# Two blocks on eight cores: more places for own-token weights and query tiles, and token spreading behind the first key scores

## What was changed

- Four more narrow blocks (10 to 13) get places in the region where later q and key products lie (narrow_beside). The ring has five slots, two of them in that same region; the last four blocks use only the first three. Blocks are issued from w_in2's block 5 on, and one unit earlier than before. Two waits guard the region (ScalarE for kk_sq, VectorE in decayed_keys).
- Nine query tiles have places beside the eight in turn. Four of them lie where the recurrence's last chunk has its factors, and are issued when its products of the levels, of u and of the output are done.
- The tokens are spread over partitions (four products and four copies) after the first key scores, and not between the query tiles.

```diff
-TILES_BESIDE = 5
+TILES_BESIDE = 9
-NARROW_HELD = 3
+NARROW_BESIDE = 14
+NARROW_HELD = 5
...
-for at in (5120, 10752, 15872, 12800, 17920, 28160)]
+for at in (5120, 10752, 15872, 12800, 28160, 23552, 26112, 20992, 30208, 17920)]
...
+        narrow_beside = [words(at, 1024) for at in (10752, 11776, 12800, 13824)]
-        narrow_ring = [words(at, 1024) for at in (5120, 6144, 9728)]
+        narrow_ring = [words(at, 1024) for at in (5120, 6144, 9728, 12800, 13824)]
...
         def narrow_slot(i):
-            return (i - NARROW_EARLY) % NARROW_HELD
+            return (i - NARROW_BESIDE) % NARROW_HELD if i < 32 else (0, 1, 2, 0)[i - 32]
+        def narrow_before(i):
+            held = [q for q in range(NARROW_BESIDE, i) if narrow_slot(q) == narrow_slot(i)]
+            return held[-1] if held else {17: 12, 18: 13}.get(i)
...
-                if i == NARROW_EARLY:
-                    sp.wait_ge(blk_mm, BLOCK0["w_in2"])
-                if i >= NARROW_EARLY + NARROW_HELD:
-                    sp.wait_ge(nar_mm, i - NARROW_HELD + 1)
+                if i < NARROW_BESIDE:
+                    sp.dma_start(narrow_beside[i - NARROW_EARLY], A["w_narrow"][i]).then_inc(beside_in, 16)
+                    return
+                if narrow_before(i) is not None:
+                    sp.wait_ge(nar_mm, narrow_before(i) + 1)
                 sp.dma_start(narrow_ring[narrow_slot(i)], A["w_narrow"][i]).then_inc(nar_in[narrow_slot(i)], 16)
...
-                    if name == "w_in2" and k in (7, 11, 15):
-                        load_narrow(NARROW_EARLY + (k - 7) // 4)
-                    if name == "w_in2" and k % 2 and k >= 29:
-                        load_narrow(k - 16)
-                        load_narrow(k - 15)
-            for i in range(UNITS["w_in2"] * 2 - 15, NARROW):
+                    if name == "w_in2" and k == 5:
+                        sp.wait_ge(blk_mm, BLOCK0["w_in2"])
+                    if name == "w_in2" and k % 2 and 5 <= k < 19:
+                        load_narrow(NARROW_EARLY + (k - 5) // 2)
+                    if name == "w_in2" and k % 2 and k >= 31:
+                        for i in {45: (31,), 47: (32,)}.get(k, (k - 14, k - 13)):
+                            load_narrow(i)
+            for i in range(33, NARROW):
                 load_narrow(i)
...
             sp.wait_ge(ym_ready, 1)
             load_tile(KD + 2)
-            load_tile(KD + 3)
+            load_tile(KD + 8)
...
             sp.wait_ge(att_pe, AFTER_PE["gate"])
+            load_tile(KD + 3)
+            sp.wait_ge(x_ready, 50)
             load_tile(KD + 4)
+            sp.wait_ge(u_ready, 5)
+            load_tile(KD + 5)
+            sp.wait_ge(ym_ready, 2)
+            load_tile(KD + 6)
+            load_tile(KD + 7)
...
+                    act.wait_ge(nar_mm, 12)
                     S_.activation(kk_sq, kk, ACT.Square).then_inc(sq_heads, 1)
...
             def decayed_keys():
+                v.wait_ge(nar_mm, 32)
...
             v.wait_ge(own_act, OWN_ACT["spread3"])
+            v.wait_ge(tile_mm, KD + TILES_BESIDE)
...
             for p in range(KD, KD + HALF):
                 query_tile(p)
-                if p == KD + TILES_BESIDE:
-                    pe.wait_ge(own_dve, OWN_DVE["normed"])
-                    spread_tokens(0)
-                    spread_tokens(1)
-                if p == KD + TILES_BESIDE + 1:
-                    spread_tokens(2)
-                    spread_tokens(3)
             query_tile(KD + HALF)
             turn_queries(0)
             query_tile(KD + HALF + 1)
             key_scores(0)
+            pe.wait_ge(own_dve, OWN_DVE["normed"])
+            for q in range(4):
+                spread_tokens(q)
```

More of the change, by code:

```diff
@@ L90 @@
 OWN_DVE = {step: n + 1 for n, step in enumerate(("copied", "gained", "turned", "mean", "rstd", "normed", "gate0", "gate1", "final", "final_mean", "out"))}
-OWN_ACT = {step: n + 1 for n, step in enumerate(("squares", "root", "spread", "spread1", "spread2", "spread3", "queries0", "turned0", "scores0", "gate0", "queries1", "turned1", "scores1", "gate1", "final_squares", "final_root"))}
-OWN_PE = {step: n + 1 for n, step in enumerate(("turned", "mean", "spread", "spread1", "spread2", "spread3", "turned0", "scores0", "turned1", "scores1", "final_mean"))}
+OWN_ACT = {step: n + 1 for n, step in enumerate(("squares", "root", "queries0", "turned0", "scores0", "spread", "spread1", "spread2", "spread3", "gate0", "queries1", "turned1", "scores1", "gate1", "final_squares", "final_root"))}
+OWN_PE = {step: n + 1 for n, step in enumerate(("turned", "mean", "turned0", "scores0", "spread", "spread1", "spread2", "spread3", "turned1", "scores1", "final_mean"))}
 AFTER_DVE = {step: n + 1 for n, step in enumerate(("means", "normed", "roped", "maxima", "probs", "bonus", "bonus_scaled", "gates"))}
@@ L129, in build @@
         ps = ctx.enter_context(nc.psum_tensor("ps", [P, 8, 512], F32))
-        tiles = [b[:, 2 * i * BLK:2 * (i + 1) * BLK] for b in (wring, hbuf, sring) for i in range(2)] + [xT[:, 0:2 * BLK]] + [arena[:, at:at + 2 * BLK] for at in (5120, 10752, 15872, 12800, 17920, 28160)]
+        tiles = [b[:, 2 * i * BLK:2 * (i + 1) * BLK] for b in (wring, hbuf, sring) for i in range(2)] + [xT[:, 0:2 * BLK]] + [arena[:, at:at + 2 * BLK] for at in (5120, 10752, 15872, 12800, 28160, 23552, 26112, 20992, 30208, 17920)]
         wv = wring[:, :].rearrange("p (s k n) -> p s k n", s=RING, k=HALF)
@@ L334, in build @@
         sel_in = sem("sel_in")
-        early_in = sem("narrow_early_in")
+        early_in, beside_in = sem("narrow_early_in"), sem("narrow_beside_in")
         nar_in = [sem(f"narrow_in{i}") for i in range(NARROW_HELD)]
@@ L371, in narrow_slot @@
         def narrow_slot(i):
-            return (i - NARROW_EARLY) % NARROW_HELD
+            return (i - NARROW_BESIDE) % NARROW_HELD if i < 32 else (0, 1, 2, 0)[i - 32]
+        def narrow_before(i):
+            held = [q for q in range(NARROW_BESIDE, i) if narrow_slot(q) == narrow_slot(i)]
+            return held[-1] if held else {17: 12, 18: 13}.get(i)
         def narrow_loads(slot, before=NARROW):
-            return len([i for i in range(NARROW_EARLY, before) if narrow_slot(i) == slot])
+            return len([i for i in range(NARROW_BESIDE, before) if narrow_slot(i) == slot])
         def tile_in(p):
@@ L381, in tile_in @@
             if k >= TILES_HELD:
-                return (w_arrived + nar_in)[k - TILES_HELD], 16 * (BLOCKS // RING if k < TILES_HELD + RING else narrow_loads(k - TILES_HELD - RING)) + 16
+                if k < TILES_HELD + NARROW_HELD:
+                    return nar_in[k - TILES_HELD], 16 * narrow_loads(k - TILES_HELD) + 16
+                return w_arrived[k - TILES_HELD - NARROW_HELD], 16 * BLOCKS // RING + 16
             times = len([q for q in range(p + 1) if tile_at(q) == k])
@@ L759, in _, with spread_copies @@
             S_.preload_act_table(ACT.Copy)
-            for q in range(4):
-                act.wait_ge(own_pe, OWN_PE["spread"] + q)
-                S_.activation(hb[:, 512 * q:512 * q + 512], ps[:, 2 + q % 2, :], ACT.Copy).then_inc(own_act, 1)
+            def spread_copies():
+                for q in range(4):
+                    act.wait_ge(own_pe, OWN_PE["spread"] + q)
+                    S_.activation(hb[:, 512 * q:512 * q + 512], ps[:, 2 + q % 2, :], ACT.Copy).then_inc(own_act, 1)
             def gelu(b):
@@ L769, in _ @@
                 act.wait_ge(tile_mm, KD + HALF * (h + 1))
+                act.wait_ge(own_dve, OWN_DVE["rstd"])
                 S_.activation(qtok[:, h], ps[:, 4 + h, 0:T], ACT.Copy, scale=g_y).then_inc(own_act, 1)
@@ L774, in _ @@
                 S_.activation(s1[:, 2 * h:2 * h + 2], ps[:, 6 + h, 0:T].rearrange("p (l n) -> p l n", n=P), ACT.Copy).then_inc(own_act, 1)
+                if h == 0:
+                    spread_copies()
                 if h == 1:
@@ L1721, in narrow @@
                     pe.wait_ge(ho_ready, 1)
-                if i >= NARROW_EARLY:
+                if i == NARROW_EARLY:
+                    pe.wait_ge(beside_in, 16 * (NARROW_BESIDE - NARROW_EARLY))
+                if i >= NARROW_BESIDE:
                     pe.wait_ge(nar_in[narrow_slot(i)], 16 * narrow_loads(narrow_slot(i), i + 1))
-                block = narrow_early[i] if i < NARROW_EARLY else narrow_ring[narrow_slot(i)]
+                block = (narrow_early + narrow_beside)[i] if i < NARROW_BESIDE else narrow_ring[narrow_slot(i)]
                 if i < 16:
```

## The program it belongs to

```python
def second_block(x, ...):
    h = rmsnorm(x, norm1_w)
    p = h @ w_in                                  # w_in2 and, for own tokens, w_narrow
    z_rwkv, q, k, v = jnp.split(p, IN_SPLITS, axis=-1)
    y_rwkv = rwkv7_bidir(z_rwkv, ...)
    y_attn = axial_gqa(q, k, v, ...)
    x = x + jnp.concatenate([y_rwkv, y_attn], axis=-1) @ w_out
    x = x + peer_ffn(rmsnorm(x, norm2_w), w_pq, sub_keys, u_tab, v_tab)
    return rmsnorm(x, normf_w)

def peer_ffn(h, w_pq, sub_keys, u_tab, v_tab):
    q = (h @ w_pq).reshape(T, 8, 2, 128)
    s = jnp.einsum('thpc,hpnc->thpn', q, sub_keys)
    # top 16 of each half's 128 scores, top 16 of their 256 sums: 16 experts per head
    act = gelu(sum over d of h * u_tab[expert]) * softmax(best)
    return sum over experts of act * v_tab[expert]
```

## Where the time went without the edit

| | before |
|---|---|
| median of three runs | 1658.21 us |
| profiled execution | 1656.35 us |
| span of its slowest core | 1654.5 us |
| cores' spans | 1637.2 to 1654.5 us |
| granted TensorE clock of the cores | 0.922 to 0.934 |
| PE / DVE / ACT busy | 88% / 56% / 41% |
| DMA mean | 215 GB/s |

### Its profile

The page is one execution under the profiler, slowest core; times in us unless marked ns, Lnnn a source line. Parts: engine busy times, 40 slices in busy tenths (PEclk is TensorE's granted clock), DMA queues, the critical chain, the costliest instruction groups (busy, mean ns, idle before and its releaser), DMA issues.

```text
span 1654.5 us, 34187 instructions; the slowest of 8 cores (1637.2 to 1654.5 us)
## 1 busy us (share of the span) xinstructions
PE 1461.5 (88%) x15070; PEld 1212.8 (73%) x15070; DVE 932.3 (56%) x1349; ACT 678.1 (41%) x968; POOL 124.7 (8%) x137
## 2 busy tenths in 40 slices
PE   7999999999999999999999999998998988823223
PEld 6888888888888888888888888886688867300000
DVE  5555686666565556644445544767767633254443
ACT  4444644455555555544434444466344423100000
POOL 0000000220000000000000000000000000034421
PEclk9999999999999999999999999999999987755555
DMA  6865554666666666666668876747760262799997
GB/s 206 264 200 178 168 165 155 215 202 195 203 204 203 197 201 203 201 207 198 202 230 260 257 235 201 233 165 252 249 209 3 92 231 104 280 322 344 336 343 284
DMA packets 83380, 355.64 MB, mean 215 GB/s; under 512 B 9248, under 2 KB 9632, under 8 KB 70560
## 3 DMA queue, kind: packets, MB, share of 16 engines
q1 hardware_dynamic: 72720, 282.12, 53.3%
q0 software_dynamic: 9216, 67.11, 11.8%
q10 hardware_dynamic: 1296, 4.21, 0.8%
HBM read 353.15 MB, written 0.26 MB: 214 GB/s over the span
## 4 chain that ended last, share of the span: by engine, by line
PE 79%; DMA 11%; DVE 6%; issue 2%; ACT 1%; POOL 1%; SPq 0%; POOLq 0%; ACTq 0%; DVEq 0%
PE ps L1574 21%; PE ps L1576 21%; PE ps L1575 21%; DMA arena<-in_u_tab,arena 5%; PE ps L1895 4%; DMA arena<-in_v_tab,arena 3%; PE ps L1821 2%; PE ps L1572 1%; DMA arena<-in_w_narrow 1%; DVE arena L1498 1%; DVE sring L844 1%; POOL arena L827 1%; PE ps L2040 1%; PE ps L1682 1%; DMA xT<-in_x 1%
## 5 line engine op out<-in xcount | busy, mean ns | idle before, releaser
L844 DVE TENSOR_TENSOR sring<-wring,sring 128x1024 bf16<-128x1024 f32 x418 | 510.8, 1227 | 463.4 <-ACT sring L511 462.7
L511 ACT ACTIVATE sring<-wring 128x1024 bf16<-128x1024 f32 x418 | 438.5, 1052 | 397.5 <-PE ps L1576 373.1
L1574 PE MATMUL ps<-hbuf,sring 128*128 128x256 bf16 x2064 | 562.9, 273 | 2.3 <-DVE aux L1194 1.3
L1576 PE MATMUL ps<-hbuf,sring 128*128 128x256 bf16 x2064 | 562.6, 273 | 0.0
L1575 PE MATMUL ps<-hbuf,sring 128*128 128x256 bf16 x2064 | 562.6, 273 | 0.0
L1574 PE MATMUL ps<-arena,sring 128*128 128x256 bf16 x1280 | 348.9, 273 | 0.0
L1575 PE MATMUL ps<-arena,sring 128*128 128x256 bf16 x1280 | 348.9, 273 | 0.0
L1576 PE MATMUL ps<-arena,sring 128*128 128x256 bf16 x1280 | 348.9, 273 | 0.0
L1574 PEld LDWEIGHTS ps<-hbuf,sring 128*128 128x128 bf16 x2064 | 201.9, 98 | 43.1 <-issue 13.8
L1576 PEld LDWEIGHTS ps<-hbuf,sring 128*128 128x128 bf16 x2064 | 202.0, 98 | 23.4
L1575 PEld LDWEIGHTS ps<-hbuf,sring 128*128 128x128 bf16 x2064 | 202.0, 98 | 23.2
(11 more groups left out here) (408 smaller groups left out, 1123.1 us busy)
## 6 DMA issues: line engine op xcount, KB each, us to landing
wring<-in_w_in SPq DMA_DIRECT2D x136, 512.0 KB, 4.3
wring<-in_mlp_in SPq DMA_DIRECT2D x128, 512.0 KB, 4.2
wring<-in_mlp_out SPq DMA_DIRECT2D x128, 512.0 KB, 4.3
arena<-in_w_narrow SPq DMA_DIRECT2D x36, 512.0 KB, 6.7
wring<-in_w_out SPq DMA_DIRECT2D x32, 512.0 KB, 4.2
wring<-in_w_tail SPq DMA_DIRECT2D x8, 1024.0 KB, 10.5
arena<-in_w_tail SPq DMA_DIRECT2D x8, 1024.0 KB, 6.5
hbuf<-in_w_tail SPq DMA_DIRECT2D x7, 1024.0 KB, 12.8
```

Of the source, the lines that this page charges most:

```text
L511: S_.activation(sv[:, n % RING, 0], wv[:, n % RING], ACT.Copy).then_inc(hi_done, 1)
L844: V.tensor_tensor(sv[:, n % RING, 1], wv[:, n % RING], sv[:, n % RING, 0], ALU.subtract).then_inc(lo_done, 1)
L1574: mm(out, sv[:, b % RING, 0, k], hi(kt)[:, at], start=first, stop=False)
L1576: ins = mm(out, sv[:, b % RING, 1, k], hi(kt)[:, at], start=False, stop=last)
```

## A guess before measuring

It took TensorE's chain from w_in2 to the last tiles, then DMA in the last 200 us, as the bound. 4.4 + 2.7 = 7.1 us off 1658.2 us gave 1651.1 us; predicted 1651 us, range 1645 to 1658.

## Timing with the edit

About level: a run takes 0.37% less time than it did.

The changed kernel took 1651.17 us against 1657.06 us (medians of 13 executions each), a ratio of 0.9963 with a 95% interval of 0.9953 to 0.9973; 0.37% of 1657 us is 6.1 us. Executions in which the cores of a die ran disturbed are left out of every ratio and mean over executions here; the medians are over all executions.

What follows compares the result with a forecast made beforehand.

Steps and rivals of the forecast that it cites:

- two places: Stage w_in2 and the way to the first gather, claimed to set the end: 4.4 us plus 2.7 us less, 7.1 us.
- own-token waits: In w_in2, TensorE's idle time for DMA of own-token blocks, 5.5 us in five waits; 4.4 us claimed gone.
- one wait of 1.1 us: In w_in2, the last block (35) still waits for block 32, so one wait may stay; four of 1.1 us go.
- the other side: Denser w_in2 lowers TensorE's clock; a tenth less over 100 us costs 10 us, giving 1661 us; slower by over 0.3%: 0.14.
- The spreading behind the scores: Before the first gather, token spreading on TensorE (1.34 and 1.38 us) moves behind the key scores; 2.7 us claimed gone.
- the nine tiles would not speed the scores: Ahead of the key scores, no query tile waited for DMA, so the nine tiles beside bring the scores no gain.
- The end follows the first gather: In the last 200 us, DMA engines are 0.99 busy at 339 GB/s, so the end moves with the first gather.
- worth 0.5 us: Before the gathers, last query tiles land before they begin instead of at 1446 us; perhaps 0.5 us, not in the sum.

## Review

### Why the prediction was right in its sum, and where its steps missed

The forecast was 1651 us, by 7.1 us less in two places; the kernel gained 6.1 us by the ratio (1651.17 us). The main cause is the first of them: the own-token weights now come early enough that TensorE no longer waits for them between the units of w_in2. With those loads alone the kernel took 1648.33 us against 1656.29 us, 0.9958 (0.9937 to 0.9979), which is the whole measured gain; with the tail part alone, nine tiles beside and the spreading behind the scores, it took 0.9997 (0.9977 to 1.0016).

**The own-token waits (forecast 4.4 us): right in kind, too small.** The stage from the first to the last own-token product lasted 142.0 to 143.6 us in four executions with the old loads and 136.2 to 137.3 us in four with the new, on average 142.5 and 136.6, so 5.9 us less, and 7.4 us less between the two profiled executions first compared. I read 5.5 us of waits on one core, the slowest, and kept one wait of 1.1 us back for the last block, whose load still waits for its forerunner. That was one error: no core has any such wait left. A dependency that stays in the program is no wait if its time has already passed. The other is that the stage lost more than its waits. They were 4.9 us on average in the four executions with the old loads (5.6 us in the first, 3.7 to 9.1 us by core). TensorE's idle time in the stage fell by 3.8 us, and its busy time, for the same matmuls at nearly the same granted clock (0.993 and 0.994), by another 2.1 us (137.5 to 135.4 us). Why the busy time is longer with pauses is not shown.

**What the recurrence gives back (forecast nothing; feared as the other side).** Behind that stage the recurrence took 196.5 us on average in the four executions with the new loads and 194.4 us in the four with the old, about 2 us more, with a mean granted TensorE clock of 0.937 against 0.948. All four new means lie above all four old ones, but by little: 195.7 is the lowest with the new loads, 194.9 the highest with the old. Over all 64 pairs of core and execution length and clock go together: the correlation is -0.64 and the slope 1.07 us for a hundredth of clock, so the 0.0105 of clock stand for 1.1 us. The trace shows where most of the difference lies. In the first 60 us of the recurrence TensorE stood at the lower level of its clock, 1.2 GHz, for 4.2 us on average with the old loads (2.1 to 5.5 us by execution) and for 7.4 us with the new (5.1 to 9.0 us). On core 5, where the change was among the largest, the same 3793 matmuls lay in 190.1 us at 0.96 before and 199.4 us at 0.91 after, while VectorE and ScalarE were as busy as before. In the Trainium skill, "TensorE: Matmul & The Clock Gate", section "What's actually happening", the clock is set by how busy the engine has lately been, 1.2 GHz when idle and 2.4 GHz when busy. The trace agrees: on core 3 after, PE was 2.48 of 5 us busy at a clock of 1.00 from 1390 to 1395 us, and in the next 5 us the clock was 0.53, near the lower level. Why the clock is lower with the new loads is not settled: the shorter stage ahead, the earlier start, and chance between executions (195.7 and 198.4 us for the same program) were not told apart. The runs bound the loss: the loads alone kept 5.6 us, as the mean over cores and executions (1641.3 against 1646.9 us, standard error 0.7), of the 5.9 us that their stage lost. So of the ten us that I named as the other side, lost to a lower clock, there is at most a small part, and that the new loads cause it is not shown.

**The spreading behind the scores (forecast 2.7 us): right at its place.** From the turn of the tokens to the first selection the five executions with the spreading behind took 12.6 us and the three with it between 15.4 us, 2.8 us less, and it is the spreading alone that does it (12.5 us with five tiles beside, as with nine). I was also right that the nine tiles would not speed the scores: alone they left that way at 15.5 us, and the kernel at 1.0004.

**"The end follows the first gather": the step that failed.** From there to the end it took 209.5 to 213.0 us, and an earlier start was not kept whole. The forecast treated the gathers as a block to be moved, and the tiles ahead of them as worth 0.5 us. With the spreading moved and only five tiles beside, direct loads still filled the DMA engines when the first gather went out: on one core two tiles of 1 MB landed after it, and VectorE started on the first rows 10.4 us after it. The means of the eight cores are 9.7 us, and 10.2 us with the new loads too. With nine tiles beside nothing is left to load, DMA is 0.01 busy in the 8 us ahead, and the means are 6.6, 6.8 and 6.6 us. So with the spreading moved and five tiles the first rows come about 3 us later than with nine; on every core the start was 8.8 us or more behind the gather with five, and 8.2 us or less with nine. The gathers as a whole lasted 212.3 and 213.0 us with five tiles and 209.7 to 212.0 us with nine (means 212.6 and 210.7), a difference of 1.9 us where the same program differs by 1.6 us between two executions. By the mean over cores and executions the four tiles brought 0.9 us with the old loads (standard error 0.6) and 0.5 us with the new (0.5), so their worth in the total is not resolved. In the Trainium skill, "DMA: Bandwidth & Descriptors", section "Measured (HBM→SBUF, 128 partitions, SWDGE, issued from GpSimd)", a core whose neighbour streams too gets about 358 GB/s; the trace agrees nearly, at 339 GB/s while 0.99 busy (before, from 1480 to 1500 us).

**What stays open.** In the time of the slowest core, the tail part cannot be told from nothing: on top of the new loads the kernel took 0.9958 without it, 0.9958 with the spreading and 0.9960 and 0.9963 with all, and the intervals are 0.001 to 0.002 to each side. By the mean over cores and executions it brings 2.6 us by itself (1644.3 against 1646.9 us), nearly the 2.8 us of its place, and on top of the loads it was not resolved. The two places together shortened their stages by 8.7 us (5.9 and 2.8), and the kernel gained 6.1 us. So the sum came out near because a term that was too small (own-token waits) was met by losses that the forecast didn't have, and not because each term was right; how the loss divides between the recurrence and the gathers is open.

### What to carry to other kernels

A pause of the bounding engine can cost more than its own length: here 4.9 us of waits for DMA went, and the stage lost 5.9 us. When a transfer misses its use by about one microsecond every few units, asking one unit earlier and having the places for it can remove all the waits. The waits differed by core from 3.7 to 9.1 us, so it is worth reading them on every core, though the slowest one, with 5.5 us, stood near the mean here. Ahead of a stage in which DMA is full, both things must be early: the work that picks the addresses and the last other transfer. With only the first of them moved its rows came about 3 us later than with both.

### What the hardware showed that I had not expected

The same program's recurrence differed by 2.7 us between two executions (means of eight cores), and single cores of one execution by up to 12 us (189 to 201 us before), in step with a granted clock of 0.97 to 0.89. Cores 6 and 7 of the execution before, from 1328 us on, held a clock of neither 1.2 nor 2.4 GHz for tens of microseconds, while cores 4 and 5 of the same die were at 1.00 from 1360 to 1390 us; core 6, columns as in the windows above:

```profile
1370.00:1380.00 10.00, 9.43 (x204) 8.94 (x206) 4.92 (x11) 2.62 (x8) 0.00 (x0) 0.81 0.37 151
1380.00:1390.00 10.00, 10.00 (x243) 9.75 (x239) 3.03 (x7) 3.71 (x10) 0.00 (x0) 0.81 0.14 29
```

With PE 9.43 and 10.00 of 10 us busy the clock stayed at 0.81. From about 1410 us on, five of the eight executions show this level, always on both cores of a pair of neighbours (0 and 1, 2 and 3, 4 and 5, or 6 and 7). A comparison of stages between two single profiles therefore carries some us of noise in this kernel; with eight of them 2 us could be placed, but not given a cause.
